# The second attention gate's row built behind the sixth key and value tile, and the first tile's keys taken ahead of the last tile's input

### What is the reference?

```
kv = modulate(h, kv_shift, kv_scale) @ w_kv            # 1024 x 1024 @ 1024 x 512
k_sh = rope_partial(kv[..., :kv_dim].reshape(B, S, A_KV_HEADS, A_HEAD_DIM), positions)
v_sh = kv[..., kv_dim:].reshape(B, S, A_KV_HEADS, A_HEAD_DIM)
u = modulate(h, sh_m, sc_m)
q = rope_partial((u @ b_w_q[j]).reshape(B, S, A_HEADS, A_HEAD_DIM), positions)
y = swa_sink_attention(q, k_sh, v_sh, b_sinks[j]) @ b_w_o[j]
h = layer_norm(DEEPNORM_ALPHA * h + (1 + g_m) * y, ln_g[2 * layer], ln_b[2 * layer])
```

### What was edited?

The row's two groups move from behind the third tile to behind the sixth, in the order of the groups, on TensorE (`t == 5`), on ScalarE (ahead of its `t == 6`) and on VectorE, which makes the diagonal after its work on the fifth tile. VectorE takes the first tile's keys and values ahead of the last tile's input.

```diff
-    add("kva", "D" * 3)
+    add("kva", "D" * 6)
     add("gm1", "A" * 2)
-    add("kvb", "D" * 5)
+    add("kvb", "D" * 2)
...
         def kv_group(t):
-            return FIRST["kva"] + t if t < 3 else FIRST["kvb"] + t - 3
+            return FIRST["kva"] + t if t < 6 else FIRST["kvb"] + t - 6
...
             for t in range(T):
-                if t == 3:
+                if t == 6:
                     make_gate_row(FIRST["gm1"])
...
             make_lo(TR_KV, T - LAG - 1)
-            for t in range(T - LAG, T):
-                key_input(t)
-                make_lo(TR_KV, t)
-
+            key_input(T - 2)
+            make_lo(TR_KV, T - 2)
...
-            for t in range(T):
+            def take_keys(t):
+
                 g = kv_group(t)
-                if t == 1:
-                    diagonal(G_M1)
-                if t in (4, T - 2):
-                    preps(*((100, 101) if t == 4 else (102, 103)))
                 v.wait_ge(group_done, g + 1)
...
                 finish_rotation(dst, 4)
+
+            take_keys(0)
+            key_input(T - 1)
+            make_lo(TR_KV, T - 1)
+            for t in range(T):
+                if t in (4, T - 2):
+                    preps(*((100, 101) if t == 4 else (102, 103)))
+                if t:
+                    take_keys(t)
                 query_u(t)
                 if t >= 2:
                     query_low(t - 2)
+                if t == 4:
+                    diagonal(G_M1)
...
-                if t == 2:
+                if t == 5:
                     build_row(FIRST["gm1"], 3)
```

More of the change, by code:

```diff
@@ L239, in groups_through @@
             second = (w - first) // 4
-            size = {"v": T * (1 + second), "kvb": 5, "o1b": 6, "out1b": 4, "op1b": 4}
+            size = {"v": T * (1 + second), "kvb": 2, "o1b": 6, "out1b": 4, "op1b": 4}
             return FIRST[names[second]] + size.get(names[second], T)
```

### Where does the old version spend its time?

The page is one execution under the profiler, slowest core; times in us unless marked ns, Lnnn a source line. Parts: engine busy times, 40 slices in busy tenths (PEclk is TensorE's granted clock), DMA queues, the critical chain, the costliest instruction groups (busy, mean ns, idle before and its releaser), DMA issues.

```text
span 2258.0 us, 27901 instructions
## 1 busy us (share of the span) xinstructions
PE 2201.2 (97%) x10254; PEld 1792.7 (79%) x10254; DVE 1236.8 (55%) x2103; ACT 701.1 (31%) x1318; POOL 154.8 (7%) x201
## 2 busy tenths in 40 slices
PE   5999999999999999999998999999999999999998
PEld 4888888878888888888887766677888888888886
DVE  7424657587545545446577566757643443443446
ACT  4201544250311312202256356646131131220222
POOL 0000220010000000000010022321000000000004
PEclk9999999999999999999999999999999999999999
DMA  7434652223323224133222011211220120120211
GB/s 288 136 103 126 114 153 94 75 66 103 103 75 121 74 91 132 56 93 123 65 92 87 31 36 38 66 47 48 65 75 28 47 66 25 57 60 24 65 37 75
DMA packets 52431, 183.94 MB, mean 81 GB/s; under 512 B 7472, under 2 KB 7648, under 8 KB 52352
## 3 DMA queue, kind: packets, MB, share of 16 engines
q1 hardware_dynamic: 44640, 161.50, 22.2%
q0 software_dynamic: 4944, 16.96, 3.6%
q10 hardware_dynamic: 2768, 4.41, 0.5%
HBM read 174.43 MB, written 8.42 MB: 81 GB/s over the span
## 4 chain that ended last, share of the span: by engine, by line
PE 90%; DVE 5%; ACT 2%; DMA 1%; issue 1%; SPq 1%; POOL 0%; ACTq 0%; DVEq 0%
PE ps L1753 27%; PE ps L1755 27%; PE ps L1754 27%; PE ps L2119 1%; PE ps L2147 1%; PE ps L2131 1%; DVE wlo L1087 1%; ACT whi L667 1%; PE ps L1770 1%; DMA resid<-in_xt 1%; PE ps L1834 1%; PE ps L1971 1%; PE ps L1956 1%; PE ps L1960 1%; DVE ulo L1370 0%
## 5 line engine op out<-in xcount | busy, mean ns | idle before, releaser
L1753 PE MATMUL ps<-uhi,whi 128*128 128x512 f32 x1152 | 451.1, 392 | 5.4 <-DVE ulo L1115 1.7
L1755 PE MATMUL ps<-uhi,wlo 128*128 128x512 f32 x1152 | 449.1, 390 | 0.0
L1754 PE MATMUL ps<-ulo,whi 128*128 128x512 f32 x1152 | 449.1, 390 | 0.0
L1753 PE MATMUL ps<-whi,hhi 128*128 128x512 f32 x1024 | 399.7, 390 | 0.0
L1755 PE MATMUL ps<-whi,hlo 128*128 128x512 f32 x1024 | 398.6, 389 | 0.0
L1754 PE MATMUL ps<-wlo,hhi 128*128 128x512 f32 x1024 | 398.5, 389 | 0.0
L1494 DVE TENSOR_TENSOR resid<-ps,resid 128x512 f32<-128x512 f32 x256 | 176.5, 690 | 352.2 <-PE ps L1755 342.2
L893 ACT ACTIVATE h_whole<-ps 128x512 f32<-128x512 f32 x128 | 76.4, 597 | 834.9 <-PE ps L1755 834.9
L1753 PE MATMUL ps<-whi,uhi 128*128 128x512 f32 x704 | 287.9, 409 | 2.8 <-DVE ulo L1651 1.4
L1087 DVE TENSOR_TENSOR wlo<-stage,whi 128x1024 fp32r<-128x1024 f32 x180 | 219.6, 1224 | 107.7 <-ACT whi L667 107.5
L1755 PE MATMUL ps<-whi,ulo 128*128 128x512 f32 x704 | 275.5, 391 | 0.0
(11 more groups left out here) (241 smaller groups left out, 2019.9 us busy)
## 6 DMA issues: line engine op xcount, KB each, us to landing
stage<-in_stream SPq DMA_DIRECT2D x276, 512.0 KB, 3.5
aux<-in_early SPq DMA_DIRECT2D x8, 512.0 KB, 7.0
early_place<-in_early SPq DMA_DIRECT2D x8, 512.0 KB, 13.5
resid<-in_xt SPq DMA_DIRECT2D x8, 512.0 KB, 15.7
resid<-in_x POOLq DMA_DIRECT2D x8, 512.0 KB, 9.8
resid_dram<-resid ACTq DMA_DIRECT2D x8, 512.0 KB, 2.6
resid<-resid_dram POOLq DMA_DIRECT2D x8, 512.0 KB, 3.7
out<-resid SPq DMA_DIRECT2D x7, 512.0 KB, 2.6
```

What stands on the lines that cost most here:

```text
L1753: pe.matmul(dst, left_hi, right_hi, start=start, stop=False)
L1754: pe.matmul(dst, left_hi, right_lo, start=False, stop=False)
L1755: return pe.matmul(dst, left_lo, right_hi, start=False, stop=stop)
```

### How fast was the old version?

| what | value |
| --- | --- |
| median of three runs | 2260.83 us (2259.63 to 2262.3) |
| profiled execution, its span | 2260.11 us, 2258.0 us |
| TensorE busy (PE) | 2201.2 us, 97% of the span |
| VectorE (DVE), ScalarE (ACT), GpSimd (POOL) busy | 55%, 31%, 7% |
| granted TensorE clock, mean | 0.996 |
| share of TensorE in the chain that ended last | 90% |
| one weight block's low part on VectorE (L1087), mean | 1224 ns |

### What was predicted before the run?

TensorE was taken to bound the kernel nearly everywhere; its 5.75 us standstill goes, but new waits behind VectorE (some 3.5 us) and ScalarE leave it about 2 us slower: 2262.9 us, range 2259.8 to 2265.8.

### Did it help?

Run time stayed within half a per cent, up by 0.18%.

The changed kernel takes 2265.11 us (median of 20 runs, 2263.11 to 2266.0), the kernel before 2260.85 us (20 runs, 2259.09 to 2262.3): 4.26 us more, a ratio of 1.0018 with a 95% interval of 1.0012 to 1.0024. The whole interval lies above 1, so the slowdown is clear of the noise. By its size it is no change by the bound of 0.2%, though the interval reaches past that bound. The profiled execution spans 2263.9 us, against 2258.0 us; the granted clock of TensorE has a mean of 0.993, against 0.996. This execution of the changed kernel is the slowest of its 20 (2266.0 us) and has the lowest mean clock; the other 19 have 0.995 or 0.996. So its trace shows more of the low clock than most executions had.

What follows compares the result with a forecast made beforehand.

Steps and rivals of the forecast that it cites:

- the sum: Over the key and value tiles: old wait removed, new waits behind VectorE and ScalarE added; about 2 us slower, 0.09%.
- the 5.75 us in which TensorE stood for the diagonal: Before the gate row: this standstill goes; TensorE stands some 3.5 us behind the sixth tile, until VectorE ends near 1227.8.
- the last two tiles would then wait for ScalarE: Behind the row: ScalarE empties its first half's bank late, so these tiles start near 1235.0, against 1232.85 before.
- From there on the order is the old one, and nothing fills the gap: From the last two tiles' start on: order as before, the delay stays; about 2 us slower, 0.09%.
- The row was priced at 3.42 us: TensorE's gate row behind the sixth tile: no cheaper than before, only later, 3.42 us, ending near 1231.2.
- norm rows that land late in the diagonal's place: Loads asked for some 16 us later hold up ScalarE's query copies: about 2268 us; chance of slower 0.09.
- The way to a clearly faster kernel that was named: VectorE and ScalarE both run ahead of the sum, neither new wait is left: about 2254.5 us; chance of faster 0.05.

### Why was the prediction right and where it fell short?

The gate row is made in three steps: VectorE writes a diagonal, TensorE multiplies it into two banks, and ScalarE copies the row out of them. The change puts all three behind the sixth tile.

- **It forecast no change by the bound of 0.2%, slightly to the slow side: 2262.9 us in a range of 2259.8 to 2265.8.** The kernel took 2265.11 us, 0.7 us under the upper end of the range and 0.18% above the kernel before; of a slowdown of 4.26 us the sum had about 2. The prediction says nothing of the clock, so that the range still held the result is in part luck.
- **That the 5.75 us in which TensorE stood for the diagonal would come back in part at the row's new place was right.** VectorE was to be done with the diagonal near 1227.8; it was, at 1226.79 + 1.65 = 1228.44 in an execution in which VectorE reached this stage 0.80 us later (the seventh tile's input copy at 1201.00, against 1200.20). TensorE stood there for 3.64 us where 3.5 were forecast.
- **That the last two tiles would then wait for ScalarE was right.** They were to start about 2.2 us later than before. Counted from the start of the third tile's last product they started 2.73 us later, 30.05 us (1206.27 to 1236.32) against 27.32 (1205.47 to 1232.79; the forecast took this start as 1232.85). ScalarE's copy of the row stands in its program behind a key copy, a query input and a rounding, and the key copy waits for transposes that TensorE makes behind the row:

```profile
1232.74 0.38 ACT L922 ACTIVATE kt<-ps 128x256 f32<-128x256 f32 x1 [9.72 <-PE ps L2081]
1233.02 1.64 ACT L813 ACTIVATE resid<-resid,addv,mulv 128x128 f32<-128x128 f32 x4
1234.56 1.04 ACT L822 ACTIVATE uhi<-resid 128x1024 fp32r<-128x1024 f32 x1
1235.51 1.24 ACT L843 ACTIVATE gate_row<-ps,ones 128x512 f32<-128x512 f32 x2
```

  ScalarE was idle for 9.72 us and then did three other things, with the row ready in its bank. With the row's copy moved ahead of them, and nothing else changed, the kernel took 2259.06 us and this wait was gone. By the Trainium skill, page "TensorE: Matmul & The Clock Gate", section "Architectural detail: the array is 16× 32×32, not 1× 128×128", ScalarE and VectorE take their instructions strictly first in, first out; the trace agrees, as the row's copy ran 2.77 us behind the key copy (1232.74 to 1235.51).
- **The step that failed is "From there on the order is the old one, and nothing fills the gap": behind the second wait the sum lets the last two tiles run as fast as before.** The order was the old one, the speed was not. In the profiled execution of the changed kernel TensorE's granted clock fell to 1.2 GHz late in the first wait and was not back at 2.4 GHz until more than 4 us into the last two tiles: these took 13.24 us in place of 11.00, 2.24 us for which the sum had nothing. The row was priced at 3.42 us, near the 3.58 that it took, but this is not its work: it was made at half clock before as well, which stands in that trace (a granted clock of 0.55 from 1211.61 to 1214.86). With products that nobody reads put into both waits, which left the row and the last two tiles to start about when they had, the clock stayed at 2.4 GHz, the row took 1.81 us, the last two tiles 11.01, and the kernel 2261.85 us. By the Trainium skill, the same page, section "What's actually happening", the low clock is the default and activity releases it; the trace agrees: 2.4 GHz in every stretch with work in both waits, 1.2 GHz from late in the first wait on without it.
- **The main cause of the slowdown, stated outright:** the wait of 5.75 us was not removed but exchanged for 3.64 us behind VectorE and 3.62 us behind ScalarE, with 0.92 us for a key copy that the prediction did not have (all waits of the stretch: 8.18 us after, 6.23 before, 1.95 more), and the half clock that these waits bring now lies over the row and the start of the last two tiles, not over the row alone. Against the full clock it costs 3.58 - 1.81 = 1.77 us in the row and 13.24 - 11.01 = 2.23 us in the tiles, 4.0 us, where it cost 3.25 - 1.81 = 1.44 us before: 2.6 us more. 1.95 + 2.6 = 4.5 of the 4.97 us by which the stretch is longer in these two executions; by medians the kernel is 4.26 us slower. How much of this is the clock is known only roughly. Filling both waits made the stretch 4.19 us shorter in the traces (39.10 us against 43.29), but gave back only 2.97 us by medians, with an uncertainty of about 2.5 us to either side; and the traced execution of the changed kernel had the lowest mean clock of its 20 (0.993, the others 0.995 or 0.996), so 4.0 us may be more than most of them lost.
- **The way to a clearly slower kernel that was named, norm rows that land late in the diagonal's place, did not come.** ScalarE begins to scale the norm rows at 1262.64, right behind a key copy at 1262.36, in the same distance as before (1256.85 behind 1256.57).
- **The way to a clearly faster kernel that was named, 2254.5 us without either wait, is not there with these two waits removed.** With the diagonal one tile sooner and the row's copy first on ScalarE, both are gone and the kernel took 2258.87 us: the last two tiles then wait 2.50 us, by the order of the banks for VectorE to empty the sixth tile's, and the clock falls behind this wait as well. With the diagonal alone one tile sooner it took 2259.97 us. What bounds the stage then seems to be VectorE's work up to the sixth tile's keys; a kernel with less of it there was not tried.

### What carries over to other kernels?

When work is moved behind a later step, follow each in-order engine through its own program up to the instruction that the next step needs: the wait comes back at whatever stands ahead of it, here a copy of the row that needed nothing of the three instructions in front of it. Look up the granted clock of every short stretch that a sum is built on: a duration read behind an idle TensorE (3.42 us for the row) may be twice the work (1.81 us), and the low clock can reach over the work between two waits and behind them, as it did here from 1227.4 to 1241. Before counting a removed wait as gain, ask which engine would end the next one; here another wait of 2.50 us stood behind the other two.

### What did the runs show of the hardware that was not expected?

The clock can fall after the work has started again. With the diagonal made one tile sooner, TensorE stood until 1230.30 and began the last two tiles at 2.4 GHz; it slowed down in the midst of their products (TensorE's timeline of that run):

```profile
1231.08 0.39 PE L1759 MATMUL ps<-whi,uhi 128*128 128x512 f32 x1
1231.30 0.52 PE L1760 MATMUL ps<-wlo,uhi 128*128 128x512 f32 x1
...
1232.04 0.63 PE L1759 MATMUL ps<-whi,uhi 128*128 128x512 f32 x1
...
1234.60 0.51 PE L1759 MATMUL ps<-whi,uhi 128*128 128x512 f32 x1
```

The granted clock of that run is 1.00 from 1230.5 to 1231.2, 0.50 from 1231.6 to 1234.4. With the row's copy first on ScalarE as well, work began again at 1229.62, and the products took 0.63 us from 1231.13 on. So the price of a wait need not stand in the wait, nor right behind it.

One wait may also lengthen the price of another. With the row between two waits, as in the changed kernel, the clock was still at 1.2 GHz 4 us after the second wait had ended at 1236.32. With only the second wait taken away (the row's copy first on ScalarE, the diagonal in its place) the clock fell after the wait for the diagonal, in the row, and was back at 1.00 from 1231.4 on, within the first microsecond of the last two tiles. That is one traced execution of each, with the fall at another place, so it is not shown that the second wait alone made the difference; the mean clocks point the same way, 0.997 in 10 of 11 executions without the second wait against 0.996 or less in all 20 with it.
